# Gate grids of four token groups in one TensorE run per eight weight tiles

## The diff under test

A step now covers eight weight tiles and four groups. The four sets have fixed places, 0 to 3. TensorE multiplies the four groups of the last eight tiles in one run behind the first tile of the next eight; only at the end of a band are the last four groups multiplied two by two, behind the fifth and the seventh tile. VectorE fills each set once between two runs, as soon as R was multiplied by what the set made before. The rows of adaLN (`ada`), one behind every fourth tile before, now stand in the first two tiles of eight. The same matmuls are made, on the same data.

```diff
-                def grid_pair(i, odd, band):
+                def grids(q, band, some=range(4)):
 
-                    pe.wait_ge(s_one, 2 * i + ((2 * layer + band) * NGRP + 2))
-                    for x in range(2):
-                        place = 2 * odd + x
+                    pe.wait_ge(s_one, 4 * q + ((2 * layer + band) * NGRP + some[-1] + 1))
+                    for x in some:
                         for t in range(GRP):
-                            grid = (O, ring)[band][place][:, t * BAND:(t + 1) * BAND]
+                            grid = (O, ring)[band][x][:, t * BAND:(t + 1) * BAND]
                             for part in range(2):
...
-                    if s == 0 and not first:
-                        grid_pair(i - 1, 1 - odd, band)
-                    if s == 2 and last:
-                        grid_pair(i, odd, band)
+                    if s == 0 and not first:
+                        grids(q - 1, band)
+                    if s == 4 and last:
+                        grids(q, band, range(0, 2))
+                    if s == 6 and last:
+                        grids(q, band, range(2, 4))
...
+                def gate_step(q, s, band, first=False, last=False):
+
                     if s == 1:
...
+                            multiply(q - 1, 0, band)
+                        one_hot(q, 0, band, first)
                     if s == 2:
...
+                        times_gates(q, 0, band)
                         if not first:
...
+                            multiply(q - 1, 1, band)
+                    if s == 3:
+                        one_hot(q, 1, band)
+                        times_gates(q, 1, band)
+                    if s == 4:
+                        if not first:
+                            multiply(q - 1, 2, band)
+                        one_hot(q, 2, band)
+                    if s == 5:
+                        times_gates(q, 2, band)
+                        if not first:
+                            multiply(q - 1, 3, band)
+                    if s == (5 if last else 6):
+                        one_hot(q, 3, band)
+                    if s == (5 if last else 7):
+                        times_gates(q, 3, band)
+                    if s == 6 and last:
+                        for x in range(4):
+                            multiply(q, x, band)
...
+                def banded(q, lo=0, first=False, ada=()):
+                    for s in range(lo, 8):
+                        ahead_whole(base + BAND, 2 * q + s // 4, s % 4)
+                        whole_sum(2 * q + s // 4, s % 4 - 1)
+                        if s < len(ada):
+                            ada_tile(ada_u, ada[s])
+                        gate_step(q, s, 0, first)
```

More of the change, by code:

```diff
@@ L50 @@
 PAIRS = NGRP // 2
+QUADS = PAIRS // 2
 POOL_ORDER = [4, 5, 6, 7, 2, 3, 0, 1]
@@ L1337, in topk_step, with keys_of_tokens @@
                             .then_inc(s_sel, 1)
-                def keys_of_tokens(i, x, side, n):
-                    at = selK[:, side, ds(2 * GRP * i + GRP * x, GRP), :]
+                def keys_of_tokens(q, x, side, n):
+                    at = selK[:, side, ds(4 * GRP * q + GRP * x, GRP), :]
                     return at[:, :, None, :].to_broadcast([P, GRP, n // 2, 2])
@@ L1345, in pairs, with one_hot @@
                     return row.rearrange("p (n two) -> p n two", two=2)[:, None, :, :].to_broadcast([P, GRP, n // 2, 2])
-                def one_hot(i, x, odd, band, first=False):
-                    nc.vector.tensor_tensor(oneB[2 * odd + x][:, :, :].rearrange("p t (n two) -> p t n two", two=2),
-                                            pairs(iota_b[:, :], KEYS), keys_of_tokens(i, x, 1, KEYS), ALU.is_equal)
+                def one_hot(q, x, band, first=False):
+                    nc.vector.tensor_tensor(oneB[x][:, :, :].rearrange("p t (n two) -> p t n two", two=2),
+                                            pairs(iota_b[:, :], KEYS), keys_of_tokens(q, x, 1, KEYS), ALU.is_equal)
@@ L1351, in one_hot @@
                     if layer or band or x or not first:
-                        dve.wait_ge(s_one, 2 * i + ((2 * layer + band) * NGRP + x))
+                        dve.wait_ge(s_one, 4 * q + ((2 * layer + band) * NGRP + x))
                     nc.vector.tensor_tensor(oneE[:, :, :].rearrange("p t (n two) -> p t n two", two=2),
                                             pairs(iota_b[:, band * BAND:(band + 1) * BAND], BAND),
-                                            keys_of_tokens(i, x, 0, BAND), ALU.is_equal).then_inc(s_eq, 1)
@@ L1358, in times_gates @@
-                def times_gates(i, x, odd, band):
-                    dve.wait_ge(s_eq, 2 * i + ((2 * layer + band) * NGRP + x + 1))
-                    gates = selG[:, ds(2 * GRP * i + GRP * x, GRP), :, :]
+                                            keys_of_tokens(q, x, 0, BAND), ALU.is_equal).then_inc(s_eq, 1)
+                def times_gates(q, x, band):
+                    dve.wait_ge(s_eq, 4 * q + ((2 * layer + band) * NGRP + x + 1))
+                    gates = selG[:, ds(4 * GRP * q + GRP * x, GRP), :, :]
@@ L1362, in times_gates, with multiply @@
                     nc.vector.tensor_tensor(
-                        oneA[2 * odd + x][:, :, :, :].rearrange("p t g (n two) -> p t g n two", two=2),
+                        oneA[x][:, :, :, :].rearrange("p t g (n two) -> p t g n two", two=2),
                         oneE[:, :, None, :].to_broadcast([P, GRP, 2, BAND]).rearrange("p t g (n two) -> p t g n two", two=2),
                         gates[:, :, :, None, :].to_broadcast([P, GRP, 2, BAND // 2, 2]), ALU.mult).then_inc(s_one, 1)
[L1367 to L1371, removed]
+                def multiply(q, x, band):
+                    dve.wait_ge(s_grid, 4 * q + ((2 * layer + band) * NGRP + x + 1))
+                    r = R[:, band * BAND:(band + 1) * BAND, ds(4 * GRP * q + GRP * x, GRP)]
+                    nc.vector.tensor_tensor(r, (O, ring)[band][x][:, :].rearrange("p (t n) -> p n t", t=GRP), r,
@@ L1372, in multiply @@
                                             ALU.mult).then_inc(s_gated, 1)
[L1374 to L1379, removed]
+                def gate_step(q, s, band, first=False, last=False):
                     if s == 1:
-                        if not last:
-                            times_gates(i, 0, odd, band)
@@ L1383, in gate_step @@
                         if not first:
[L1384 to L1388, removed]
-                    if s == 2:
[L1390 to L1394, removed]
@@ L1395, in gate_step @@
-                    if s == 3 and not last:
-                        times_gates(i, 1, odd, band)
-                        if not first:
-                            multiply(i - 1, 1, 1 - odd, band)
+                            multiply(q - 1, 0, band)
+                        one_hot(q, 0, band, first)
+                    if s == 2:
+                        times_gates(q, 0, band)
+                        if not first:
+                            multiply(q - 1, 1, band)
+                    if s == 3:
+                        one_hot(q, 1, band)
+                        times_gates(q, 1, band)
@@ L1446, in _ @@
                         dve.wait_ge(s_bank_a, 4 + ACT_EVACS + ACT_PER_LAYER * layer + QUERY_NARROW + BAND)
[L1447 to L1457, removed]
@@ L1458, in _ @@
-                banded(KT + 1, 1)
-                banded(KT + 2, 0)
-                modulations(5 + 6 * layer, 6 + 6 * layer, (), 1.0 / GATE_UNIT)
[L1461 to L1466, removed]
+                    gate_step(0, s, 0, first=True)
+                def banded(q, lo=0, first=False, ada=()):
[5 more added lines that the diff above has]
+                        gate_step(q, s, 0, first)
@@ new lines, in _ @@
+                banded(0, 4, first=True)
+                for q in range(1, KT // 2 + 1):
+                    at = ADA_U[layer] + 2 * (q - 1)
+                    banded(q, ada=(at, at + 1))
+                modulations(5 + 6 * layer, 6 + 6 * layer, (), 1.0 / GATE_UNIT)
+                with dve.Fori(KT // 2 + 1, QUADS - 1) as q:
+                    banded(q)
+                for s in range(8):
+                    i = PAIRS - 2 + s // 4
+                    if s == 7:
+                        whole_sum(i, 2)
@@ L1467, in _ @@
                         low_gated(0, 0)
                         low_gated(0, 1)
[L1469 to L1472, removed]
+                    ahead_whole(base + BAND, i, s % 4)
+                    if s < 7:
+                        whole_sum(i, s % 4 - 1)
+                        gate_step(QUADS - 1, s, 0, last=True)
                 base = BASE["v", layer]
@@ L1481, in _ @@
                 dve.wait_ge(s_bank_a, 4 + ACT_EVACS + ACT_PER_LAYER * (layer + 1))
[L1482 to L1492, removed]
+                for s in range(8):
+                    ahead_gated(s // 4, s % 4)
+                    gate_step(0, s, 1, first=True)
+                with dve.Fori(1, QUADS - 1) as q:
```

(54 more changed lines are left out.)

## The computation

```python
def _peer(h, w_q, k1, k2, u_tab, v_tab):
    ...
    best, pos = lax.top_k(cand, PEER_TOPK)
    eidx = jnp.take_along_axis(cidx, pos, axis=-1)
    gate = jax.nn.softmax(best, axis=-1).astype(h.dtype)

    def block(args):
        hc, ic, gc = args
        act = jnp.einsum('chkd,cd->chk', jnp.take(u_tab, ic, axis=0), hc)
        return jnp.einsum('chk,chkd->cd', _gelu(act) * gc, jnp.take(v_tab, ic, axis=0))
```

## Where the time went without the edit

| | |
|---|---|
| time, median of 3 executions | 1841.42 us (1840.49 to 1843.94) |
| profiled execution, its own time and span | 1841.61 us, 1839.8 us |
| TensorE matmuls (PE) busy | 1823.6 us (99%) |
| VectorE (DVE) busy | 1511.7 us (82%) |
| ScalarE (ACT) busy | 965.7 us (52%) |
| share of PE in the chain that ended last | 85% |
| PE idle at L1896, first product with `v`, waiting for gateL | 0.7 us |

### One profiled run, no edit

How to read it: one execution, slowest core, us unless ns; L and a number is a source line. 1 busy time by engine, 2 the same in 40 slices (tenths; PEclk the granted TensorE clock), 3 DMA queues, 4 the chain that set the end, 5 groups by cost and what they waited for, 6 DMA issues and landing times.

```text
span 1839.8 us, 35135 instructions
## 1 busy us (share of the span) xinstructions
PE 1823.6 (99%) x11712; PEld 1588.5 (86%) x11712; DVE 1511.7 (82%) x2803; ACT 965.7 (52%) x1616; POOL 450.2 (24%) x225
## 2 busy tenths in 40 slices
PE   8999999999999999999999999999999999999998
PEld 7999988888888888888889998888888888888887
DVE  6775889979998888888878589987999888885555
ACT  6654455655555444445555545565555544445554
POOL 6056588950000000000000358893000000000000
PEclk9999999999999999999999999999999999999999
DMA  9866455556555555588874455556655555555553
GB/s 381 331 237 220 160 185 190 185 196 218 203 173 169 177 177 171 186 308 320 325 263 150 162 168 187 184 191 205 217 194 172 166 179 172 182 171 191 193 190 134
DMA packets 104182, 376.40 MB, mean 205 GB/s; under 512 B 12464, under 2 KB 12464, under 8 KB 103856
## 3 DMA queue, kind: packets, MB, share of 16 engines
q1 hardware_dynamic: 103392, 373.37, 59.6%
q0 software_dynamic: 432, 2.10, 0.3%
q10 hardware_dynamic: 288, 0.06, 0.0%
HBM read 374.43 MB, written 1.05 MB: 204 GB/s over the span
## 4 chain that ended last, share of the span: by engine, by line
PE 85%; DVE 6%; DMA 4%; ACT 2%; POOL 1%; issue 1%; SPq 0%; ACTq 0%; DVEq 0%; POOLq 0%
PE ring L1841 19%; PE O L1896 13%; PE O L1898 13%; PE O L1897 13%; PE ring L1844 10%; DMA raw<-in_u 3%; PE ring L1807 3%; PE ring L1550 2%; PE ring L1551 2%; PE ring L1552 2%; DVE wL L931 2%; ACT wH L560 2%; PE ring L1833 2%; PE ring L1812 1%; POOL wL L507 1%; PE O L1833 1%
## 5 line engine op out<-in xcount | busy, mean ns | idle before, releaser
L560 ACT ACTIVATE wH<-raw 128x1024 fp32r<-128x1024 f32 x597 | 633.3, 1061 | 794.0 <-DMA raw<-in_v 361.9
L931 DVE TENSOR_TENSOR wL<-raw,wH 128x1024 fp32r<-128x1024 f32 x384 | 470.2, 1225 | 172.6 <-ACT wH L560 167.8
L1841 PE MATMUL ring<-hX,wH 128*128 128x512 f32 x1984 | 500.3, 394 | 0.1
L1841 PEld LDWEIGHTS ring<-hX,wH 128*128 128x128 f32 x1984 | 356.9, 189 | 64.0 <-issue 0.7
L1896 PE MATMUL O<-wH,gateH 128*128 128x512 f32 x1024 | 402.4, 393 | 0.7 <-DVE gateL L1431 0.7
L1898 PE MATMUL O<-wH,gateL 128*128 128x512 f32 x1024 | 399.4, 390 | 0.0
L1897 PE MATMUL O<-wL,gateH 128*128 128x512 f32 x1024 | 398.9, 390 | 0.0
L520 POOL TENSOR_TENSOR wL<-raw,wH 128x1024 fp32r<-128x1024 f32 x128 | 320.0, 2508 | 49.4 <-ACT wH L560 48.2
L1844 PEld LDWEIGHTS ring<-hX,wL 128*128 128x128 f32 x1984 | 270.8, 191 | 19.4
L1844 PE MATMUL ring<-hX,wL 128*128 128x256 f32 x1984 | 276.6, 283 | 0.0
L1898 PEld LDWEIGHTS O<-wH,gateL 128*128 128x128 f32 x1024 | 192.3, 188 | 40.4
(11 more groups left out here) (217 smaller groups left out, 2273.9 us busy)
## 6 DMA issues: line engine op xcount, KB each, us to landing
raw<-in_u SPq DMA_DIRECT2D x256, 512.0 KB, 3.3
raw<-in_v SPq DMA_DIRECT2D x256, 512.0 KB, 3.3
ada_v<-in_ada SPq DMA_DIRECT2D x40, 512.0 KB, 4.6
raw<-in_w_q SPq DMA_DIRECT2D x30, 512.0 KB, 3.3
ada_m<-in_ada SPq DMA_DIRECT2D x24, 512.0 KB, 5.0
raw<-in_w_in SPq DMA_DIRECT2D x23, 512.0 KB, 4.3
ada_f<-in_ada SPq DMA_DIRECT2D x16, 512.0 KB, 15.1
raw<-in_w_out SPq DMA_DIRECT2D x16, 512.0 KB, 3.5
```

What stands on the lines that cost most here:

```text
L560: nc.scalar.activation(wH[s % RAW][:, :], (place or raw[s % RAW])[:, :], ACT.Copy).then_inc(s_h, 1)
L931: nc.vector.tensor_tensor(wL[s % RAW][:, :], raw[s % RAW][:, :], wH[s % RAW][:, :].bitcast(fp32), ALU.subtract).then_inc(s_low, 1)
L1841: mm(bank[:, :], wH[s][:, k * P:k * P + P], hX[:, k, :, :].rearrange("p two t -> p (two t)"), start=(k == 0), stop=False)
```

## Expected

TensorE, busy for 99% of the span, was taken as the bound. Gains of 2 to 2.5 us and some 1 us, less 1 to 2 us at band turns, gave about 2 us less: 1839.5 us, range 1835.5 to 1844.5.

## Measured

New time over old: 1.0047, so close to no change.

The changed kernel took 1851.29 us (median of 6 executions, 1848.44 to 1853.11), the kernel before 1841.56 us on the same chip. The ratio is 1.0047, with a 95% interval of 1.0037 to 1.0057: slower, by 9.7 us in the medians. The profiled execution took 1853.11 us with a span of 1851.3 us, so differences between the two traces come out up to 2 us larger than those of the medians.

What follows compares the result with a forecast made beforehand.

Steps and rivals of the forecast that it cites:

- What an interruption of the tiles by a run of grids costs: TensorE, tiles of both bands: 0.07 to 0.09 us a run beyond its matmuls, 2 to 2.5 us for 28 runs.
- Its buffers reach about a tile ahead, so I expect no steady wait: Tiles with adaLN rows: VectorE's work is nearly as long as TensorE's, but its buffers prevent a steady wait.
- The short waits of TensorE for the gated one-hots: Should go, one-hots being finished about a tile ahead; with the beginnings of runs, some 1 us gained together.
- The way to the other side that was named, VectorE starving TensorE in the tiles with rows (1847 us): Uneven VectorE load costs 0.7 us in each of eight groups, turns unhidden too; slower by over 0.2%: chance 0.20.
- The ends of the bands: Turn to the second band: four multiplications of R behind the last run add 0.5 to 1 us wait, twice.

## Review

### Why the prediction was wrong

The forecast was about 2 us less, 1839.5 us, between 1835.5 and 1844.5 us. Measured were 1851.29 us against 1841.56 us.

**What an interruption of the tiles by a run of grids costs: right.** The forecast was 0.07 to 0.09 us beyond the matmuls, or 2 to 2.5 us for the 28 runs that go, and some more for the beginning of a run. In the first band eight tiles with one run of 64 took 24.31 us, with two runs of 32 they took 24.40 us; in the second band 23.77 against 23.91 us. With 14 runs less in the first bands of both layers and 14 in the second, that is about 3.3 us gained.

**"Its buffers reach about a tile ahead, so I expect no steady wait": this step failed, and it is the main cause of the loss.** It weighed VectorE's busy time against TensorE's and took the arrival of the weight tiles as given. But the change also moved VectorE's adaLN rows. In the load queue each row's load waits for a row buffer that VectorE has to free, with a weight tile behind it that waits for nothing any more. The row moved from the end of a tile to behind two operations of the next. The tile behind its load started at least 3.56 us after its slot was free, instead of 1.89 us; ScalarE waited 4.22 us for it and VectorE 1.62 us, and eight tiles took up to 25.8 us instead of 24.31 us. That makes 7.0 us in both layers, against 2.0 us in the kernel before. With nothing but the row loads moved two weight tiles back in the queue, the changed kernel took 1842.59 us, 0.9996 of the kernel before. With nothing but the rows moved one tile later in VectorE's sequence and the grids left two by two, the kernel before took 1860.91 us, 1.0097 of what it took unchanged. The short waits of TensorE for the gated one-hots, which the forecast let go, grew in the first bands from 1.3 to 4.7 us.

The Trainium skill, in "Perfetto Trace Analysis", section "DMA Instruction — HWDGE (DVE, Sync)", describes the order: the issuing sequencer waits for a DMA's semaphores, has its descriptors made, and is only then free for its next instruction. The trace agrees: the weight tile was issued 0.37 us behind the row, at least 3.56 us after its slot had come free.

**The way to the other side that was named, VectorE starving TensorE in the tiles with rows (1847 us): right in place, wrong in cause, a little too small.** It was put at 0.7 us in each eight tiles; three of the four stretches of a layer lost 0.4 to 1.5 us. And the amount of VectorE's work was not the reason: with the row loads moved back it was as busy (23.1 to 23.4 us of 24.31 us), and TensorE had no gap in these tiles.

**The ends of the bands: too small by more than half, and only in part for the reason given.** Forecast were 1 to 2 us, at the turns from the first band to the second, for four multiplications of R behind the last run. The last seven tiles of `u` with their runs lost 1.5 and 2.0 us in the two layers against 0.3 and 0.8 us before: 2.4 us more. TensorE's wait at the first product with `v`, the one that was forecast, grew from 0.7 to 1.6 us in both layers together; a wait for the one-hots of the last run, 0.4 and 0.9 us, came to it. The ends of the second band, at which the forecast put nothing, waited another 1.0 us in each layer. So the ends take back 4.4 us, more than the 28 runs give. This fits the two kernels with the row loads moved back in the queue, 1842.59 us with the grids gathered and 1840.90 us with the grids two by two. It was read from the traces; no run changed the ends alone.

**What stays open.** The two traces differ by 11.5 us. About 3 us of it lie in stages that the change does not touch, and 1.5 us in the first stretch of layer 1, where one weight tile landed late; neither was followed up.

### What to carry to other kernels

A queue that loads for two consumers is a dependency between them: for each load ask not only when its buffer comes free but what stands in front of it in the queue, and whose progress that waits for. When an operation moves in an engine's sequence, look up what its semaphore releases; a low-priority load belongs behind the urgent ones, at a point where its buffer has surely come free. An engine that is 95% busy (VectorE, 23.14 of 24.31 us) has no time for a wait of 1.6 us in each period, however few per cent its busy share shows as free.

### What the runs showed of the hardware that was not expected

Shifting one operation of 1.2 us by less than two microseconds in VectorE's sequence, once in four tiles, cost 18 us (1860.91 us against 1843.05 us for the kernel before beside it). A weight tile that was in flight together with the row issued ahead of it took 4.3 to 4.6 us from issue to landing in the changed kernel, where its page gives a median of 3.5 us, and 4.2 to 5.1 us in the kernel before (median 3.3 us). Both kernels pay this; the later issue is what the change added.
